# Two-layer hybrid decoder step: wide products of the even layer's end move from GpSimd to VectorE, with a reordered end, an earlier high part and a later store

## The diff under test

It has three parts. At the even layer's end the four wide products (ko, qin, shs, hws2) go from GpSimd to VectorE; ScalarE makes the high parts of tiles 14 and 15 in other places and delays the last exponential; VectorE makes the low part of tile 14 ahead of the placing of queries, picks the hgrn states before it gates the heads, gates the first two pairs before and the last two behind the chunk steps, and makes a chunk step of one scalar_tensor_tensor for each head pair in place of two wide tensor_tensors. In both layers ScalarE makes the high part of the second down tile inside the loop over the FFN tiles. The new keys are stored later, together with the new values.

```diff
@@ -747,24 +747,11 @@
 
-            for m in range(4):
-                drained(pool, ("lin", "ev_in_b", m))
-            pool.wait_ge(exp_ready, 4)
-            pool.wait_ge(fk_ready, HC)
+            pool.wait_ge(exp_ready, 3)
             nc.gpsimd.tensor_copy(fl, qin[:, :, HCK - 1::HCK]).then_inc(hg_pool, 1)
-            pool.wait_ge(hg_pool, 1)
-            nc.gpsimd.tensor_tensor(ko, ko, zk[:, :, 0:L], ALU.mult).then_inc(hg_pool, 1)
-            nc.gpsimd.tensor_tensor(qin, qin, zq[:, :, 0:L], ALU.mult).then_inc(hg_pool, 1)
 
...
             pool.dma_start(mix[:, :, 0:NM], A["memx"]).then_inc(memx_in, 16)
-            nc.gpsimd.tensor_tensor(shs, shs, zf[:, :, L:T].unsqueeze(3).broadcast_to([128, HC, NS, HD]),
-                                    ALU.mult).then_inc(sdec_ready, 1)
-            full(pool, ("ho", G4[3]))
-            drained(pool, ("lin", "ev_in_b", 11))
-            nc.gpsimd.tensor_tensor(hws2, cst("i2", 64).unsqueeze(1).unsqueeze(1).broadcast_to([128, HC, NS, HD]),
-                                    zi[:, :, L:T].unsqueeze(3).broadcast_to([128, HC, NS, HD]),
-                                    ALU.mult).then_inc(w_ready, 1)
             drained(pool, ("kv", 7))
...
@@ -819,8 +806,9 @@
             pool.wait_ge(hn_done, hn_no[("moba", 7)] + 1)
+            drained(pool, ("lin", "od_in", 11))
+            full(pool, ("PT", "moba", H - 1))
             store(A["o_k"], zo[:, 4:8, :], kv_stored)
-            drained(pool, ("lin", "od_in", 11))
             store(A["o_v"], zo[:, 8:12, :], kv_stored)
...
@@ -1122,8 +1110,8 @@
             f(kx, d1, ACT.Exp, scale=-1.0).then_inc(exp_ready, 1)
+            pieces_high("ev_in_b", 14)
             f(qin, bcs, ACT.Exp).then_inc(exp_ready, 1)
-            f(ko, d2, ACT.Exp).then_inc(exp_ready, 1)
 
...
@@ -1131,15 +1119,22 @@
             so_copy("gdn")
-
-            def last_in_b(i):
-                in_b(12 + i)
-                if i < 2:
-                    pieces_high("ev_in_b", 14 + i)
-            headnorm("gdn", HC, T, 1.0 / HD, out_rows("gdn"), last_in_b)
+            f(ko, d2, ACT.Exp).then_inc(exp_ready, 1)
+            rows = out_rows("gdn")
+            hn_square("gdn", 0, T, rows(0))
+            pieces_high("ev_in_b", 15)
+            in_b(12)
+            hn_square("gdn", 1, T, rows(1))
+            in_b(13)
+            hn_square("gdn", 2, T, rows(2))
+            in_b(14)
+            hn_square("gdn", 3, T, rows(3))
+            in_b(15)
+            hn_roots("gdn", 0, T, 1.0 / HD)
             for t in range(NCH):
...
                 copy_out(("htv", t), hvt[:, t, :], bank(("htv", t))[:, :])
+            hn_roots("gdn", 2, T, 1.0 / HD)
             act.wait_ge(mix_ready, HC)
...
@@ -1247,9 +1242,8 @@
                 for i in range(FT + 2):
-                    if 1 <= i < FT:
+                    if 1 <= i <= FT:
                         weights_high(l, i + 1)
-                    if 1 <= i <= FT:
                         n = l * FT + i - 1
...
@@ -1259,7 +1253,7 @@
                 for m in range(KC):
-                    if m < KC - 1:
+                    if 0 < m < KC - 1:
                         weights_high(l, FT + m + 1)
...
@@ -1760,8 +1754,7 @@
             state_out("hgrn", shs, 2)
-            pe.wait_ge(hg_dve, 2)
-            pe.wait_ge(hg_pool, 3)
+            pe.wait_ge(hg_dve, 3)
             for t in range(NCH):
...
@@ -1790,6 +1783,7 @@
             end(mm(b[:, 128:160], bd, qks.rearrange("p c s -> p (c s)")))
+            pe.wait_ge(hg_dve, 4)
             for t in range(NCH):
...
@@ -2557,21 +2551,28 @@
             tt(qx, qx, zq[:, :, 0:L], ALU.mult).then_inc(hg_dve, 1)
+            pieces_low("ev_in_b", 14)
             dve.wait_ge(fk_ready, HC)
...
             place_queries(qfs)
-            pieces_low("ev_in_b", 14)
             pieces_low("ev_in_b", 15)
-            dve.wait_ge(zg_ready, 4)
-            headnorm("gdn", HC, T, lambda i: oT[:, i, :], lambda i: col("gdn_norm"), lambda i: tmp[:, i % 2, :],
-                     gated(zg, 0))
+            dve.wait_ge(exp_ready, 4)
+            tt(ko, ko, zk[:, :, 0:L], ALU.mult).then_inc(hg_dve, 1)
+            dve.wait_ge(hg_pool, 1)
+            tt(qin, qin, zq[:, :, 0:L], ALU.mult).then_inc(hg_dve, 1)
+
+            def rows_gated(heads):
+                headnorm("gdn", heads, T, lambda i: oT[:, i, :], lambda i: col("gdn_norm"), lambda i: tmp[:, i % 2, :],
+                         gated(zg, 0))
             drained(dve, ("lin", "ev_in_b", 11))
             full(dve, ("sT", "gdn"))
-            dve.wait_ge(mix_ready, HC)
             pick_states("hgrn")
+            dve.wait_ge(zg_ready, 4)
+            dve.wait_ge(picked_ready, 2)
+            rows_gated((0, 1))
             dve.wait_ge(att_zero, 1)
...
@@ -2579,7 +2580,6 @@
                                         blocks(("att", g))), ("att", g))
-            dve.wait_ge(hg_pool, 1)
             for k in range(8):
...
@@ -2587,10 +2587,13 @@
                     drained(dve, ("kv", k - 1))
-                    step(tt(nxt, SH[k], fl[:, :, k:k + 1].broadcast_to([128, HC, HD]), ALU.mult))
-                    drain(tt(nxt, nxt, kv, ALU.add), key)
+                    for c in range(HC):
+                        ins = stt(nxt[:, c, :], SH[k][:, c, :], fl[:, c, k:k + 1], kv[:, c, :], ALU.mult, ALU.add)
+                    drain(ins, key)
                 else:
                     drain(V.tensor_copy(nxt, kv), key)
+            rows_gated((2, 3))
+            dve.wait_ge(mix_ready, HC)
             full(dve, ("sT", "hgrn"))
...
@@ -2598,6 +2601,11 @@
             drain(ins, ("sT", "hgrn"))
+            full(dve, ("sO", "hgrn"))
+            tt(shs, shs, bc4(zf[:, :, L:T]), ALU.mult).then_inc(sdec_ready, 1)
+            full(dve, ("ho", G4[3]))
+            tt(hws2, cst("i2", 64).unsqueeze(1).unsqueeze(1).broadcast_to([128, HC, NS, HD]), bc4(zi[:, :, L:T]),
+               ALU.mult).then_inc(w_ready, 1)
             headnorm("hgrn", HC, T, lambda i: oT[:, i, :], lambda i: col("hgrn_norm"), lambda i: tmp[:, i % 2, :],
```

## The program it belongs to

```python
# each layer
h = x + Mixer(rmsnorm(x)); h = h + MemXAttn(rmsnorm(h), mem); y = h + ConvFFN(rmsnorm(h))
# even layer: gated DeltaNet (8 heads of 64, "gdn") beside HGRN2 (8 heads of 64, "hgrn"), from one input projection
f = lb + (1 - lb) * sigmoid(hf); qh = silu(hq)
# HGRN2, evaluated in chunks of 32 positions; Bc = cumsum(log f) in the chunk
att = tril((q * exp(Bc - ref)) @ (k * exp(ref - Bc)).T)
q_in, k_out, f_last = q * exp(Bc), k * exp(Bc[-1] - Bc), exp(Bc[-1])
def step(S, xs):
    o = att @ v + q_in @ S
    S = S * f_last[:, None] + k_out.T @ v
    return S, o
o = rmsnorm(o, gain) * silu(gate)      # for the heads of either kind
x = x + concat(o_a, o_b) @ ev_w_out
# odd layer: MoBA block-sparse attention over paged keys and values (new keys o_k, new values o_v), beside an S5 scan
# each layer's end: gated FFN with a short convolution, 2816 wide, then @ ffn_w_down
```

## The kernel as it stood

| what | value |
|---|---|
| median of 3 runs | 1048.42 us (1047.42 to 1049.56) |
| profiled execution | 1047.55 us, span 1045.7 us |
| TensorE busy | 989.4 us, 95% |
| weight loads | 879.3 us, 84% |
| VectorE busy | 714.9 us, 68% |
| ScalarE busy | 429.5 us, 41% |
| GpSimd busy | 105.0 us, 10% |
| granted TensorE clock, mean | 0.964 |
| TensorE's longest sums of waits | 7.3 us for VectorE's low weight parts, 6.5 us for pages of values, 5.8 us for VectorE's first scaled rows |

### One profiled run, no edit

One profiled execution on the slowest core, in us unless ns is written; L12 is line 12 of the kernel. 1 busy time (PEld: TensorE's weight loads), 2 busy tenths in 40 slices (PEclk: granted clock), 3 DMA queues, 4 the chain that ended last, 5 costly groups with the idle time before them and its releaser, 6 DMA issues.

```text
span 1045.7 us, 21028 instructions
## 1 busy us (share of the span) xinstructions
PE 989.4 (95%) x8388; PEld 879.3 (84%) x8388; DVE 714.9 (68%) x1530; ACT 429.5 (41%) x815; POOL 105.0 (10%) x205
## 2 busy tenths in 40 slices
PE   7997999889999999999999987798999999999996
PEld 5876988768897999999998774467899799999996
DVE  5875648763865798986657676596275579898642
ACT  3443226623664544444422113522276453434320
POOL 0010011211010021211000000001000002121100
PEclk9998999968999999999999997989999999999999
DMA  8331023522494455465546788974944555556531
GB/s 343 130 128 42 4 86 127 197 82 86 151 390 185 169 168 196 166 218 184 178 147 249 255 311 289 325 216 169 377 159 149 189 183 176 185 179 209 210 113 42
DMA packets 41571, 192.46 MB, mean 184 GB/s; under 512 B 4602, under 2 KB 5754, under 8 KB 24578
## 3 DMA queue, kind: packets, MB, share of 16 engines
q1 hardware_dynamic: 35858, 165.30, 45.3%
q0 software_dynamic: 4576, 24.25, 6.0%
q10 hardware_dynamic: 1040, 1.57, 0.4%
HBM read 183.75 MB, written 7.35 MB: 183 GB/s over the span
## 4 chain that ended last, share of the span: by engine, by line
PE 74%; issue 10%; DVE 7%; SPq 3%; DMA 3%; ACT 2%; POOL 0%; DVEq 0%; ACTq 0%; POOLq 0%
PE bank L1384 72%; DVE work L2138 3%; SPq L692 2%; PE bank L1387 1%; DVE work L2141 1%; DMA ring<-in_pool_v 1%; DMA ring<-in_pool_k 1%; SPq L665 1%; ACT work_r L856 1%; DVE ring_r L2138 1%; DMA x<-in_x 1%; DVE work L3041 1%; ACT work L856 0%; DVE ch L2423 0%; DVE sq L2138 0%
## 5 line engine op out<-in xcount | busy, mean ns | idle before, releaser
L1384 PE MATMUL bank<-h_r,ring_r 128*128 128x264 f32 (+1 forms) x896 | 237.7, 286 | 0.2 <-DVE ring_r L2138 0.2
L856 ACT ACTIVATE work_r<-ring 128x2048 fp32r<-128x2048 f32 (+1 forms) x60 | 125.0, 2087 | 191.7 <-PE bank L1384 191.7
L1384 PE MATMUL bank<-h_r,work_r 128*128 128x264 f32 x704 | 200.7, 285 | 0.0
L1384 PE MATMUL bank<-sq_r,work_r 128*128 128x264 f32 x704 | 199.9, 284 | 0.0
L2138 DVE TENSOR_TENSOR ring_r<-ring,work_r 128x2048 fp32r<-128x2048 f32 (+1 forms) x60 | 150.1, 2505 | 48.1 <-ACT work_r L856 48.1
L1384 PE MATMUL bank<-h,ring 128*128 128x264 f32 x720 | 170.5, 394 | 1.4 <-DMA ring<-in_od_in 1.4
L1384 PEld LDWEIGHTS bank<-h_r,ring_r 128*128 128x128 f32 x896 | 162.6, 188 | 0.9 <-issue 0.6
L1384 PEld LDWEIGHTS bank<-h,ring 128*128 128x128 f32 x720 | 137.8, 193 | 28.0 <-issue 4.2
L1384 PE MATMUL bank<-work_r,ring_r 128*128 128x264 f32 (+1 forms) x480 | 135.8, 283 | 0.0
L1384 PEld LDWEIGHTS bank<-h_r,work_r 128*128 128x128 f32 x704 | 132.2, 188 | 1.1 <-issue 0.9
L1384 PEld LDWEIGHTS bank<-sq_r,work_r 128*128 128x128 f32 x704 | 132.5, 188 | 0.1
(11 more groups left out here) (285 smaller groups left out, 1350.3 us busy)
## 6 DMA issues: line engine op xcount, KB each, us to landing
ring<-in_gu SPq DMA_DIRECT2D x44, 1024.0 KB, 4.9
ring<-in_down SPq DMA_DIRECT2D x16, 1408.0 KB, 6.1
ring<-in_pool_k SPq DMA_DIRECT2D x64, 256.0 KB, 3.8
ring<-in_pool_v SPq DMA_DIRECT2D x64, 256.0 KB, 4.1
ring<-in_ev_in_a SPq DMA_DIRECT2D x8, 1024.0 KB, 6.8
ring<-in_ev_in_b SPq DMA_DIRECT2D x8, 1024.0 KB, 4.9
work<-in_cv POOLq DMA_DIRECT2D x8, 1024.0 KB, 15.6
ring<-in_od_in SPq DMA_DIRECT2D x8, 1024.0 KB, 5.0
```

Of the source, the lines that this page charges most:

```text
L856: return nc.scalar.activation(out, in_, func, **k)
L1384: return nc.tensor.matmul(out, lhsT, rhs, start=start, stop=stop, skip_group_check=True)
```

## Expected

TensorE, busy 95% of the span, was taken as the bound: 3.90 + 4.30 less 1.5 plus 2.8 gives 9.5 us, and 7.5 us more from the clock. Likeliest 1031.5 us, range 1024 to 1041.

## Timing with the edit

Run time went down by 1.3%.

| | before | after |
|---|---|---|
| median | 1047.92 us (1041.77 to 1049.56, 4 runs) | 1031.20 us (1028.43 to 1034.48, 4 runs) |
| profiled execution / span | 1047.55 / 1045.7 us | 1033.70 / 1031.9 us |
| TensorE busy | 989.4 us | 984.3 us |
| VectorE / GpSimd busy | 714.9 / 105.0 us | 718.8 / 98.5 us |
| granted clock, mean | 0.964 | 0.967 |

The ratio of the times is 0.9866, interval 0.9834 to 0.9898 (the two medians alone would give 0.9840); 16.7 us lie between the two medians and 13.8 us between the two profiled spans. Each trace is of one execution, and executions of one kernel differ by several microseconds: the one traced after the change, 1033.70 us, is among the two longer of four. The forecast was 1031.5 us.

What follows compares the result with a forecast made beforehand.

Steps and rivals of the forecast that it cites:

- The first wait: Even layer's end, before the last-but-one input product: 3.90 us goes with tile 14's low piece made earlier, GpSimd's product removed.
- The second wait: Even layer's end, before the key-value products: 4.30 us behind all four gated heads goes when hgrn states are picked first.
- What stays as waits: Even layer's end: about 1.5 us of the two waits stays, for copies and for the recurrence on VectorE.
- The clock: Even layer's end: if it stays up, the 6.58 and 12.18 us stretches shrink by 40%, 7.5 us; six chances in ten.
- The down products: Where they begin, TensorE's stalls of 1.45 and 1.33 us for the second tile's low part both go: 2.8 us.
- The later store: Storing keys and values later was counted as zero.
- VectorE's added load: Four wide products, some 7 us, fit VectorE's free stretches; landing ahead of the recurrence with clock down, 1053 us; slower 0.04.

## Looking back

### Why the prediction was right, and which steps were off

**Main cause.** The even layer's end, from TensorE's first gdn norm to the second halves of the output projection (the stretch), became 12.2 us shorter, 49.7 to 37.6 us: TensorE stands still 5.7 us less there (8.48 to 2.76 us), and its unchanged products run 6.4 us faster, because without the long waits the granted clock stays at the higher level for longer. With the even layer's end alone the kernel took 1033.25 us beside 1048.37, ratio 0.9868 (0.9824 to 0.9913), and the whole change 1031.20 us beside 1047.92, ratio 0.9866.

**The sum.** The forecast added 6.7 us of waits, 2.8 us for the down products and 7.5 us of clock, 17.0 in all, and 16.7 us lie between the medians. The traces hold 5.7, 2.9 and 6.4 us, less 1.2 us lost elsewhere: 13.8 in all. That the median fell within 0.3 us of the forecast is luck: the executions of either kernel spread over 6 to 8 us, and part of the clock's share came at another place than forecast.

**The first wait (3.90 us, called for by the low part of tile 14).** The forecast gave two reasons, that the low part now comes ahead of the placing of queries and that GpSimd's product next to it goes. The second was enough. With the low part behind the placing again, and ScalarE's high part still early, TensorE did not wait and the kernel took 1029.67 us. That high part was not put back by itself, so its share is not known. With the four products back on GpSimd and the new order kept, three VectorE products took 5.92 us in place of 1.46, ending as GpSimd's product ended, a wait of 1.90 us came back at the next tile, and the stretch grew by 5.0 us to 42.6. Before, the two copies of 64x32 had taken 4.60 us beside GpSimd's products and they took 0.36 us after. The Trainium skill, page "SBUF — State Buffer", section "SBUF: two separate sides", says of the port pair that GpSimd and VectorE share that, between a VectorE instruction with two SBUF inputs and a GpSimd instruction that reads SBUF, the one that starts first keeps it for its whole instruction and "the other fully blocks"; the trace agrees, with a 0.49 us step of two such inputs that took 3.19 us and ended within 0.4 us of GpSimd's.

**The second wait (4.30 us, for the picking of states behind all four gated heads).** Half of it: the picking frees a PSUM bank that the scores need. With the picking behind all gated heads again, a wait of 2.11 us returned on top of the remaining 1.81, the stretch was 43.0 us and the kernel took 1035.43 us. The other half, by the trace before, was GpSimd's third product, which the forecast did not name here: beside it one gating step took 2.50 us in place of 0.49 and put the picking off by 2.0 us.

**What stays as waits, put at 1.5 us.** Too small: 1.81 us for ScalarE's reading of the norms' banks and 0.95 us for the recurrence on VectorE, 2.76 in all. The recurrence's new form, one operation for each head pair, was not tried alone; its seven steps behind the first took about 6.8 us before and 7.0 after. The waits gave 5.7 us where 8.20 less 1.5, 6.7 us, had been summed.

**The clock, 7.5 us if it stays up, at six chances in ten.** This step was wrong in its form and near in its size. The clock held through the scores and key-value products (4.72 us with all scores, where the key-value products and half of the scores took 6.58 and the other half 1.16), but fell again in the heads' outputs, which went only from 12.18 to 10.86 us and not 40% down; with the even layer's end alone, behind the same waits, they took 12.18 us still. Instead the input tiles behind the first wait gained, which had not been counted: their stretch from 13.36 to 7.75 us holds 3.9 us of wait and 1.7 of clock. So 6.4 us came, partly elsewhere. Throwaway matmuls show the cause. In the kernel before, with its waits filled and none removed, the key-value products took 4.12 us against 6.58 and the time fell to 1040.48 us beside 1045.83 (ratio 0.9959, interval 0.9936 to 0.9981). In the changed kernel, with its last two waits filled, the outputs took 7.41 us, the stretch 32.4 us and the whole 1024.16 us beside 1045.83 (ratio 0.9795, where the change alone has 0.9866). These fillers are wide, 512 and 256 columns; whether narrower ones would do was not tried. The Trainium skill, page "TensorE: Matmul & The Clock Gate", section "What's actually happening", has it that "the default state is throttled, and activity releases the throttle"; the trace agrees, with a granted clock of 1.00 over the whole stretch in the filled kernel against 0.82 in the changed one.

**The down products, 2.8 us.** Right. TensorE's waits for low weight parts fell from 7.3 to 0.5 us, of which 3.9 are the first wait; with ScalarE's high part of the second down tile (and the store) put back they were 3.6 us. Only the traces show it: with that part of the change left out the ratio of the times was 0.9868, with it 0.9866.

**The later store, zero.** Nothing against it was seen: the part with the attention over pages took 174.1 to 177.2 us in three traces with the early store and 173.8 to 178.5 in five with the late one. It is also where about 1.2 us of the profiled execution's gain went: 177.2 us before, 178.4 after. The store was not timed alone, so an effect within that scatter, some 3 us either way, stays open.

**VectorE's added load.** The forecast feared 7 us of products ahead of the recurrence and 1053 us. The products cost 6.9 us, but the price did not come: two of the four products (2.35 us for both) lie where VectorE would have waited for the samples' states, the other two (2.29 us each) behind the recurrence, ahead of the hgrn norms; TensorE waits for none of them.

### What to carry to other kernels

Price a wait of a TensorE-bound kernel at its length and at what the clock loses behind it: here the two were about equal, and filling the waits with throwaway matmuls gave back 3.5 us of the second half before the change, and 5.2 us after it, without touching the first. A wide GpSimd product cost VectorE up to its own length where the two met, so look in VectorE's timeline for small operations that end together with one of GpSimd's. When VectorE work frees a PSUM bank for the next product, put it ahead of work that nobody waits for.

### What was not expected of the hardware

Behind two waits of only 1.81 and 0.95 us, with some 5 us of small products between them, the granted clock fell from 1.00 to 0.50 and stayed there for about 13.6 us; with both filled it stayed at 1.00, and the stretch was 5.2 us shorter. In the kernel before with its long waits filled, waits of 0.77 and 1.04 us were followed by the same fall. And a copy of 64x32, 0.18 us by itself, can take 2.3 us on VectorE, the length of the GpSimd product beside it.
